# Three joints of a three-block kernel: a deferred first norm, rope angles on GpSimd, and the last norm's weights beside the last sums

## The edit

- **First norm.** `x` is loaded in two halves of its columns from the sync queue, ahead of the stream; the stream no longer waits for the constants. Of these only the first 128 columns (the identity) are needed at the start. The raw `x` is transposed as soon as its first half is there, and the scales go to where the banks are taken out, as in the later layers. Chunk 0 comes ahead of the low-rank product (`down_pe`) and of the bias vectors, which were at the very beginning. The low-rank bias, once a 17th row of the product, is now added by VectorE after scaling.
- **Angles.** The 23 small operations of the rope angles run on GpSimd at the head of the program. The sine and the exponential for `lam` run in the odd layer of block 1.
- **Last norm.** VectorE multiplies each half of `h` by the last norm's weights as soon as it is summed; after the scale is known VectorE scales tile 0 and ScalarE tile 1, and each tile is stored from its own queue.

```diff
+def set_up_sync(k):
+    x = k.a["x"].rearrange("b (t p) d -> p (b t) d", p=P)
+    k.nc.sync.dma_start(k.h[:, :, 0:512], x[:, :, 0:512]).then_inc(k.s["x_first"], 16)
+    k.nc.sync.dma_start(k.h[:, :, 512:1024], x[:, :, 512:1024]).then_inc(k.s["x_last"], 16)
 def set_up_act(A, k):
-    for dst, src in ((k.h[:, :, :], a["x"].rearrange("b (t p) d -> p (b t) d", p=P)),
-                     (k.cols[:, :], a["cols"]), (k.consts[:, :], a["consts"])):
-        A.e.dma_start(dst, src).then_inc(s["first"], 16)
+    A.e.dma_start(k.consts[:, 0:P], a["consts"][:, 0:P]).then_inc(s["first"], 16)
+    A.e.dma_start(k.cols[:, :], a["cols"]).then_inc(s["first"], 16)
+    A.e.dma_start(e.down, a["gla_down"]).then_inc(s["first"], 16)
...
+    A.e.dma_start(k.consts[:, P:N_CONST], a["consts"][:, P:N_CONST]).then_inc(s["params"], 16)
     A.e.wait_ge(s["first"], 48)
 def sync_program(k):
-    sp.wait_ge(k.s["first"], 48)
+    set_up_sync(k)
     stream_part(k, k.main, 0, part, 0)
...
 def block1_pe(T, k):
-    bias_vectors_pe(T, k)
-    norm_pe(T, k, TWO, D, hn_of(k))
+    T.e.wait_ge(k.s["x_first"], 16)
+    turn_first(T, k)
+    T.next(k.s["parts_low"], 2)
     even_pe(T, k)
 def even_pe(T, k):
+    T.e.wait_ge(k.s["x_last"], 16)
+    T.tell(first_products(T, k, None, 0), k.main.used)
+    T.chunk += 1
     down_pe(T, k, g)
-    chunk_pe(T, k, 0, TWO, after0)                 # after0: gate_pe behind tile 1
+    bias_vectors_pe(T, k)
+    chunk_pe(T, k, 1, TWO, after1)                 # after1: gate_pe behind tile 0
...                                                # sums_pe stays in chunk 2, later helpers move by one
 def block1_act(A, k):
-    norm_act(A, k, k.h_tile, TWO, D, "norm0", k.xT)
+    A.tell(A.e.copy(k.smallT[0][:, 0:128], Even(k).down), k.s["down_high"])
+    A.e.wait_ge(k.s["x_last"], 16)
+    deferred_act(A, k, "norm0", None, 0, 0, start=True)
     even_act(A, k)                                 # evac_act(..., r=r) for all 11 chunks
 def block1_dve(V, k):
-    norm_dve(V, k, k.h_tile, TWO, D, "norm0", k.xT, hn_of(k))
...
+    turn_first_dve(V, k, "norm0")
+    split_low(V, k, k.main, 0)
+    turn_last_dve(V, k, "norm0")
+    scale_h_dve(V, k)
+    split_low(V, k, k.main, 1)
     even_dve(V, k)
 def even_dve(V, k):
+    for t in range(NT):
+        ins = V.e.scalar_tensor_tensor(g.t2[:, t, :], g.z[:, t, :], scale_of(k)[:, t:t + 1], g.b_up, ALU.mult, ALU.add)
...
 def odd_act(A, k):
-    preload(A, k, ACT.Exp)
+    before_attention_act(A, k)                     # sine of the angles, then exp for lam
 def odd_dve(V, k):
     for m in range(7):
         split_low_next(V, k, c0 + m + 2)
+        if m == 1:
+            weight_dve(V, k)                       # product and sum for lam
 def block2_act(A, k):
-    before_attention_act(A, k)
     mixer_act(A, k)
 def block2_dve(V, k):
-    before_attention_dve(V, k)                     # 23 operations, then exp waited for
     mixer_dve(V, k)                                # weighed_dve, two operations, ahead of rope
 def gpsimd_program(k):
+    angles_pool(G, k)                              # the same angles on GpSimd
     block3_pool(G, k)
 def block3_dve(V, k):                              # its end
+    V.e.wait_ge(*V.next(k.s["final_loaded"], 16))
     for half in range(2):
+        cols = slice(half * 512, (half + 1) * 512)
         for t in range(NT):
             dense_out_dve(V, k, t, half)
+        V.e.wait_ge(*V.told(k.s["ffn_added"]))
+        for t in range(NT):
+            V.step(V.e.tensor_tensor(gained[:, t, cols], k.h[:, t, cols], k.wide[:, 0, cols], ALU.mult))
     r = scale_h_dve(V, k)
-    for t in range(NT):
-        V.tell(V.e.scalar_tensor_tensor(k.h[:, t, :], k.h[:, t, :], r[:, t:t + 1], k.wide[:, 0, :], ALU.mult,
-                                        ALU.mult), k.s["final_done"])
+    V.tell(V.e.tensor_scalar(k.h[:, 0, :], gained[:, 0, :], r[:, 0:1], None, ALU.mult), k.s["final_done"])
```

More of the change, by code:

```diff
@@ L115 @@
 SIGNALS = (
-    "added angled bias_loaded bias_made centred chosen_made cleared conv_high conv_low conv_made conv_z copied "
-    "counted diff down_high down_made down_ready down_split ends evac expd exped exps ffn_added ffn_made "
-    "final_done final_loaded first gained gated gated_mm gla_done gla_made gla_scored half_made heads_a "
+    "added angled angles_made bias_loaded bias_made centred chosen_made cleared conv_high conv_low conv_made "
+    "conv_z copied counted diff down_high down_made down_ready down_split ends evac expd exped exps ffn_added "
+    "ffn_made final_done final_loaded first gained gated gated_mm gla_done gla_made gla_scored half_made heads_a "
     "heads_turned heads_v idx_added idx_made index_roped kd_made ke_made kept ki_copied ki_turned kr_copied "
     "kr_turned kv_added left line_stored logged masked masked_l meta_parts meta_turned mixed mla_roped normed "
[L121 to L124, removed]
+    "ones_set out_stored outed p_loaded params parts_high parts_low plain pool_roped probs_turned prod prod_out "
+    "qk_roped reduced relu_made root route_made routed router_loaded rows_stored0 rows_stored1 scaled scored "
+    "small_made small_out soft spatial_done spatial_loaded spread squared states summed topped turned var_made "
+    "var_sq weighed wsn_ready x_first x_last xs_act xs_dve z_made z_scaled").split()
 class Kernel:
@@ L332, in parts_made @@
     T.e.wait_ge(k.s["parts_low"], T.passed[k.s["parts_low"].num])
-def pair_made(T, k, kt):
-    T.e.wait_ge(k.s["parts_low"], T.passed[k.s["parts_low"].num] - 3 + kt // 2)
 def preload(A, k, func):
     A.e.activation(k.small[0:1, 218:219], k.small[0:1, 216:217], func)
[L348 to L362, removed]
 def newton(V, k, out, var, scratch, done=None):
@@ L376, in newton @@
     V.tell(V.e.tensor_tensor(out, out, scratch, ALU.mult), V.own if done is None else done)
[L379 to L410, removed]
 def scale_of(k):
@@ L1194, in set_up_dve @@
     V.step(V.e.tensor_tensor(k.both_gains[:, 8:16], k.col_set("final2"), k.col_set("attn3"), ALU.mult))
[L1197 to L1203, removed]
 def bias_vectors_pe(T, k):
     bucket = k.logit[0:33, :, :, :].rearrange("p a t k -> p a (t k)")
-    T.e.wait_ge(k.s["params"], 96)
+    T.e.wait_ge(k.s["params"], 128)
     for kind in range(2):
@@ L1385, in __init__ @@
         self.state = k.area(3072, 3, 2 * P)
-        self.up, self.downT = k.work[0:17, 4608:4864], k.work[0:17, 4864:5120]
+        self.up, self.downT = k.work[0:16, 4608:4864], k.work[0:16, 4864:5120]
         self.attT = k.area(5120, 4, NT, P)
@@ L1389, in __init__ @@
                                      for at in (0, 512, 1024))
-        self.decay = wide[:, 1536:1544]
+        self.decay, self.b_up = wide[:, 1536:1544], wide[:, 1600:1856]
         self.down = k.proj[:, 8064:8192]
@@ L1444, in gate_pe @@
 def gate_pe(T, k, g):
-    T.e.wait_ge(*T.next(k.s["cleared"]))
     T.e.wait_ge(*T.next(k.s["down_ready"]))
@@ L1499, in even_pe, with after1, after2, after4 @@
     a = g.swa(k)
+    T.e.wait_ge(k.s["x_last"], 16)
+    T.tell(first_products(T, k, None, 0), k.main.used)
+    T.chunk += 1
     down_pe(T, k, g)
-    def after0(t):
-        if t == 1:
-            gate_pe(T, k, g)
-    chunk_pe(T, k, 0, TWO, after0)
-    chunk_pe(T, k, 1, TWO)
-    def after2(t):
-        if t == 0:
+    bias_vectors_pe(T, k)
+    def after1(t):
+        if t == 0:
+            gate_pe(T, k, g)
+    chunk_pe(T, k, 1, TWO, after1)
+    def after2(t):
+        if t == 1:
             sums_pe(T, k, g)
     chunk_pe(T, k, 2, TWO, after2)
-    def after3(t):
-        if t == 1:
+    chunk_pe(T, k, 3, TWO)
+    def after4(t):
+        if t == 0:
             T.e.wait_ge(*T.next(k.s["ke_made"]))
             Jobs(T, k, g.jobs, EVEN_BANKS).pe(T, k, range(2))
-    chunk_pe(T, k, 3, TWO, after3)
-    def after4(t):
-        if t == 1:
[L1521 to L1526, removed]
+    chunk_pe(T, k, 4, TWO, after4)
+    def after5(t):
+        if t == 0:
+            T.e.wait_ge(*T.next(k.s["cleared"]))
+            gla_scores_pe(T, k, g)
+    chunk_pe(T, k, 5, TWO, after5)
+    def after6(t):
+        if t == 1:
             gla_out_pe(T, k, g)
@@ L1565, in even_act @@
     g, s = Even(k), k.s
[L1566 to L1569, removed]
-    bias_vectors_act(A, k)
[L1571 to L1579, removed]
+    a, r = g.swa(k), scale_of(k)
+    split_high_next(A, k, 2)
+    scaled(A, k)
+    evac_act(A, k, g.pr, 0, r=r)
+    A.e.wait_ge(*A.next(s["down_made"]))
+    A.tell(A.e.copy(g.downT, k.ps[0:16, 2, 0:SEQ]), s["down_ready"])
+    bias_vectors_act(A, k)
+    split_high_next(A, k, 3)
+    A.e.wait_ge(*A.next(s["z_scaled"]))
+    A.step(A.e.activation(g.t1, g.t2, ACT.Abs))
+    A.join()
     A.step(A.e.activation(g.t1, g.t1, ACT.Exp, scale=-1.0))
@@ L1582, in even_act @@
     A.tell(A.e.activation(g.t1, g.t1, ACT.Ln, bias=1.0), s["logged"])
-    split_high_next(A, k, 3)
-    evac_act(A, k, g.pr, 1)
+    evac_act(A, k, g.pr, 1, r=r)
+    bias_rows_act(A, k)
     split_high_next(A, k, 4)
```

(124 more changed lines are left out.)

13 lines of the change are left out of this document (5 added, 8 removed).

## The computation

```python
def rmsnorm(x, g):                                  # all norms here have this form
    y = x * rsqrt(mean(x * x, axis=-1) + 1e-6)
    return y * g

def first_block(x, ...):                            # x: (1, 256, 1024), f32
    h = x
    h = h + even_layer(rmsnorm(h, norm_gain[0]), ...)   # gated linear attention + windowed attention
    h = h + odd_layer(rmsnorm(h, norm_gain[1]), ...)    # block attention
    return rmsnorm(h, final_gain)

# in even_layer: all projections are hn @ w_in (1024 x 2832); 16 of the columns are the gate's low rank
#   log_a = log_sigmoid((hn @ w_in[:, 1024:1040]) @ gla_w_up + gla_b_up) / 16

def second_block(x, positions, ...):                # layers 0 and 1
    z = rms_norm(h, ln_mix[0]) @ a_w_in
    q, k = rope_partial(q, positions), rope_partial(k, positions)   # cos, sin of position * frequency
    lam = exp(sum(lp[0] * lp[1])) - exp(sum(lp[2] * lp[3])) + 0.2
    ...                                             # attention, convolution, FFN, 8-expert MoE

def third_block(x, ...):
    ...
    h = h + swiglu(rmsnorm(h, ffn_norm_g), w_gate, w_up, w_down)
    return rmsnorm(h, final_norm_g)
```

## The kernel as it stood

| | |
|---|---|
| median of 3 executions | 2061.47 us |
| profiled execution | 2065.79 us, span 2064.3 us |
| TensorE busy | 1941.7 us (94%) |
| VectorE busy | 1404.1 us (68%) |
| ScalarE busy | 1219.7 us (59%) |
| GpSimd busy | 38.4 us (2%) |
| chain that ended last, by engine | TensorE 75%, VectorE 10%, ScalarE 6%, issue 6%, DMA 2% |
| granted TensorE clock, mean | 0.972 of full speed |

### Profiler output for the unedited kernel

How to read it: one execution, slowest core, us unless ns; L and a number is a source line. 1 busy time by engine, 2 the same in 40 slices (tenths; PEclk the granted TensorE clock), 3 DMA queues, 4 the chain that set the end, 5 groups by cost and what they waited for, 6 DMA issues and landing times.

```text
span 2064.3 us, 38388 instructions
## 1 busy us (share of the span) xinstructions
PE 1941.7 (94%) x13371; PEld 1741.9 (84%) x13371; DVE 1404.1 (68%) x2176; ACT 1219.7 (59%) x2076; POOL 38.4 (2%) x60
## 2 busy tenths in 40 slices
PE   7989879899999989999999999999999798999997
PEld 6959769799989878898988888888887697779996
DVE  5565565754456768888888888888886465655444
ACT  5435445554456567777777777777775465445443
POOL 0000000000000000000000000000000022200000
PEclk9979989999999989999999999999999899999999
DMA  8416234455546449898989898989997342125552
GB/s 288 160 62 214 92 98 138 145 174 181 178 151 210 156 142 346 312 353 306 352 304 356 301 354 308 352 305 352 325 342 278 102 155 82 62 89 166 183 183 81
DMA packets 128279, 451.10 MB, mean 219 GB/s; under 512 B 15055, under 2 KB 19824, under 8 KB 127938
## 3 DMA queue, kind: packets, MB, share of 16 engines
q1 hardware_dynamic: 119808, 436.26, 61.3%
q10 hardware_dynamic: 8386, 13.69, 2.0%
HBM read 448.82 MB, written 4.22 MB: 219 GB/s over the span
## 4 chain that ended last, share of the span: by engine, by line
PE 75%; DVE 10%; ACT 6%; issue 6%; DMA 2%; ACTq 0%; DVEq 0%; SPq 0%
PE ps L259 22%; PE ps L260 21%; PE ps L261 21%; DVE low L244 4%; ACT high L235 3%; PE ps L1071 2%; PE ps L1054 1%; DMA ring<-in_stream 1%; PE ps L2647 1%; PE ps L711 1%; PE ps L2611 1%; DVE xT_low L325 1%; PE ps L975 1%; DVE xT_low L2693 1%; DVE work L801 1%
## 5 line engine op out<-in xcount | busy, mean ns | idle before, releaser
L244 DVE TENSOR_TENSOR low<-ring,high 128x1024 fp32r<-128x1024 f32 x832 | 985.5, 1222 | 260.6 <-ACT high L235 256.1
L259 PE MATMUL ps<-high,xT_high 128*128 128x256 f32 (+1 forms) x3256 | 960.1, 295 | 33.1 <-DVE xT_low L325 14.5
L235 ACT CAST high<-ring 128x1024 fp32r<-128x1024 f32 x832 | 839.5, 1054 | 183.3 <-PE ps L261 163.1
L260 PE MATMUL ps<-low,xT_high 128*128 128x256 f32 (+1 forms) x3256 | 940.1, 289 | 0.0
L261 PE MATMUL ps<-high,xT_low 128*128 128x256 f32 (+1 forms) x3256 | 937.2, 288 | 0.0
L259 PEld LDWEIGHTS ps<-high,xT_high 128*128 128x128 f32 x3256 | 615.0, 189 | 55.5 <-DVE xT_low L325 17.0
L260 PEld LDWEIGHTS ps<-low,xT_high 128*128 128x128 f32 x3256 | 617.3, 190 | 12.0
L261 PEld LDWEIGHTS ps<-high,xT_low 128*128 128x128 f32 x3256 | 614.5, 189 | 9.3
L259 PE MATMUL ps<-high,smallT_high 128*128 128x512 f32 (+2 forms) x582 | 243.5, 418 | 11.1 <-DVE smallT_low L806 8.4
L261 PE MATMUL ps<-high,smallT_low 128*128 128x512 f32 (+2 forms) x582 | 226.1, 388 | 0.0
L260 PE MATMUL ps<-low,smallT_high 128*128 128x512 f32 (+2 forms) x582 | 225.8, 388 | 0.0
(11 more groups left out here) (335 smaller groups left out, 1179.8 us busy)
## 6 DMA issues: line engine op xcount, KB each, us to landing
ring<-in_stream SPq DMA_DIRECT2D x832, 512.0 KB, 5.5
bias_rows<-bias_line ACTq DMA_DIRECT2D x2, 1536.0 KB, 14.2
wide<-in_wide_rows ACTq DMA_DIRECT2D x5, 512.0 KB, 5.2
work<-bias_rows ACTq DMA_DIRECT2D x2, 1024.0 KB, 9.5
h<-in_x ACTq DMA_DIRECT2D x1, 1024.0 KB, 5.0
work<-bias_rows ACTq DMA_DIRECT2D x2, 512.0 KB, 5.2
out<-h ACTq DMA_DIRECT2D x2, 512.0 KB, 2.7
consts<-in_consts ACTq DMA_DIRECT2D x1, 933.0 KB, 6.5
```

What stands on the lines that cost most here:

```text
L235: A.e.copy(k.high[:, slot, cols], k.ring[:, slot, cols]).then_inc(flow.high_made, 1)
L244: V.e.tensor_tensor(k.low[:, slot, cols], k.ring[:, slot, cols], k.high[:, slot, cols].bitcast(F32), ALU.subtract).then_inc(flow.split, 1)
L259: T.e.matmul(out, x[0], w[0], start=start, stop=False, **more)
L260: T.e.matmul(out, x[0], w[1], start=False, stop=False, **more)
```

## Forecast, written ahead of the run

TensorE (94% busy) was taken to bound the kernel, so its idle time at three places counts: head 3.5, between the blocks 8 and end 1.4 us sum to 12.9, or 2048.5 us from 2061.5, range 2041 to 2056.

## Timing with the edit

The kernel needs nearly the same time, 0.43% less.

Over 20 executions each, the changed kernel takes 2054.81 us (2051.18 to 2059.16) and the one before 2063.48 us (2056.7 to 2069.5): ratio 0.9957, 95% interval 0.9948 to 0.9965, or 8.7 us less. 12.9 us were forecast. The median of 3 from which the forecast counted (2061.47) lay 2.0 us under that of 20.

A forecast was written before the change was run, and what follows sets the result against it.

The forecast's parts named there:

- The pause: Between the blocks: angles gone, the split starts at 293.1 and TensorE resumes 7.1 us earlier; counted 8 us with the clock.
- spared low clock: Behind TensorE's pause between the blocks: the shorter pause should save about 1 us of low clock, within the 8 us.
- The head: First norm deferred, so chunk 0 no longer waits for norm and constants in series; counted 3.5 us.
- chunk 0 can start once its split is made: At the head: chunk 0 starts at about 13 us instead of 23.20 and ends near 21 instead of 29.35.
- the start of chunk 1: At the head: near 26 us, after low-rank product and bias vectors, instead of 29.35 plus the gate's 1.12.
- The bias vectors and the fuller ScalarE: At the head: bias vectors' 2.72 us, formerly in idle time, now count; already full ScalarE gets two evacuations for one.
- could hand back: At the sums of the gates: full ScalarE, with two evacuations for one, could lose a microsecond or two of the gain.
- the feared stall at the gates' sums: Strongest counter-case: late first chunks and serial gate chain on full ScalarE stall TensorE some 14 us more, giving 2063 us.
- The end: Last norm: 2.48 us for two tiles become one tile on each of two engines side by side; counted 1.4 us.
- the two stores start together: At the kernel's end: both tiles' stores start at the same time, part of the 1.4 us counted there.
- the band that had been given 0.25: Whole kernel: time within 0.5% of the kernel before, chance 0.25; faster by over 0.5% had 0.73, slower 0.02.

## Review

### Why the prediction was right in direction and about 4 us too high

The main cause of the gain is the shorter pause of TensorE between block 1 and block 2: 3.19 us where it was 10.38. With only the rope angles, their sine and the exponential of the weight moved away from there, and the first norm and the end left as they were, the kernel took 2054.04 us against 2062.93 of the kernel before. With everything else changed and only that put back, it took 2062.37.

- **The pause (forecast 8 us; 7.95 us in one pair of traces, 7.3 on average).** VectorE's small operations began at 293.05 us, its next split at 300.22, and TensorE stood for 10.38 us on that split. The forecast said that the split would follow the rewriting of `h` at once and that TensorE would resume 7.1 us earlier. The pause fell to 3.19 us, 7.19 less. The forecast added a microsecond for a spared low clock. In the changed kernel's profiled execution it is there (over the first 5.4 us behind the pause the granted clock is 1.00 instead of 0.58), but that is luck: in four other traces the same pause of 3.2 us was followed by 0.68 three times and by 0.50 once. On average the stretch from the last half sum ahead of the pause to the first in the next block (a half sum is VectorE's adding of 512 columns to `h`) became 7.3 us shorter, which is the pause and no more. The forecast also spoke of VectorE alone. In the kernel before, VectorE's chain was done at 297.48; then ScalarE took the sine, loaded a table, took the exponential and made its half of the next split (from 299.16), and VectorE's split waited for that. With the sine and the exponential put back on ScalarE behind the double norm, and nothing else, the pause was 4.81 us. So 5.6 of the 7.2 us came from VectorE's operations and 1.6 from the table loads, and the 7.1 us were reached only because the change moved both. The Trainium skill, page "ScalarE: Activation LUTs", section "What ACT_TABLE_LOAD costs", puts a switch of tables at about 1.28 us of loading and 1.38 us of draining, 2.66 in all. The loading agrees. The draining doesn't show here: two loads, a sine and an exponential took 2.94 us together (290.65 to 293.59).

- **The head, up to the gates' sums in the third chunk of the first layer's weights (forecast 3.5 us; 1.3 us at the gates' sums in one pair of traces, 0.9 on average).** This is the step that failed: "chunk 0 can start once its split is made, at about 13 us by my estimate, and ends near 21", where chunk 0 is the first of the streamed weights and its split the making of `high` and `low`. It ended at 23.7. Its products took the 8 us that the forecast gave them, but the first started at 15.45: the split was ready only at 14.57, and four transposes stood between. The forecast also set the start of chunk 1 (near 26) against 29.35 plus the gate's 1.12, as if the gate's product were gone; it takes 1.13 us at 31.01, half a chunk later. Like for like the forecast lead was 29.35 - 26, or 3.4 us, and chunk 1 began at 27.95, 1.4 us ahead.

  Two things were left out. First, the wait for small inputs did not get shorter: 64 KB of low-rank weights, issued at 1.69 us beside x and the stream, landed at 8.40, later than all constants had before (8.22). With the stream held back they were there at 7.1, but the split of chunk 0 then began 2.6 us later; that order only moves the wait. Second, the order on TensorE: the last eight transposes stand behind the wait for chunk 0's split, four of them behind twelve products too, so that they ended near 19 us though both halves of x had landed by 6.8 us (issued by 1.26, 5.5 under way at most). With them ahead of that wait chunk 0 was done at 22.06 in one trace and at 22.83 in another, and the lead at the gates' sums was 3.0 and 2.2 us.

  The lead of the new head does not show in the time by itself: with the head and the end changed and the angles back in their old place, the kernel took 2062.37 us against 2062.93, a ratio of 0.9995 (0.9981 to 1.0008). Nor does it show at a later mark, the even layer's last half sum: 164.44 and 164.82 us in two traces with the old head, 164.18, 165.18 and 165.24 in three with the new one. The stretches at the lower clock fall differently in each execution (the mean from 125 to 145 us is 0.63 to 0.83 in the traces here) and move such a mark by a microsecond. Whether the lead is lost behind the sums or only hidden by that is not shown.

- **The bias vectors and the fuller ScalarE.** That the bias vectors now count was right, with 1.46 us instead of the 2.72 they took in the idle time. Neither the microsecond or two that ScalarE "could hand back" nor the feared stall at the gates' sums came: TensorE shows no wait there, and from the gate's product to the last group of the sums it is 11.84 us in both kernels.

- **The end (forecast 1.4 us; 0.57 us).** The scaling did end 1.4 us sooner behind the last matmul. The missing term is the stores: "the two stores start together" was counted as if each kept its own duration. From the first store's issue to the end it took 3.96 us before and 4.00 us after, so the gain is only what the first store gained, about 0.6 us. The Trainium skill, page "DMA: Bandwidth & Descriptors", section "Issuing engines are not separate DMA queues", says that transfers issued from different engines run on the same 16 DMA engines and interleave. The trace agrees: the second store took 3.6 us instead of 2.8, and for two microseconds the DMA engines were busy without a break in either kernel.

The parts of the one pair of traces add up to 1.3 + 7.95 + 0.57, or 9.8 us; the means over all traces to 0.9 + 7.3 + 0.6, or 8.8, against 8.7 us in the medians. The time lies in the stated range of 2041 to 2056 us, near its upper end. It is 6.3 us over the 2048.5: 4.2 because the gain was smaller, and 2.0 because the median of 3 executions from which the forecast counted lay that much under the median of 20. The chance of 0.73 for more than 0.5% was too high: 8.7 us of 2063.5 is 0.42%, just inside the band that had been given 0.25. The threshold was 10.3 us, and a sum of 12.9 us of which 4.5 (the head and the spared low clock) were estimates did not bear that chance.

### What to carry to other kernels

Price a change by the pause of the bound engine that it shortens, and follow every engine in that pause: moving VectorE's operations away was worth 5.6 us of it, and the full 7.2 came only because ScalarE's table loads left as well. When work is brought forward on an in-order engine, check what each instruction stands behind: eight transposes whose data had long landed stood behind a wait for something else. Moving them ahead in the two places where this held made the gain 13.3 us instead of 8.7, and the larger part of that lay in a layer that the change had not touched. Spreading the two last stores over two queues did not shorten them, because together they kept the DMA engines busy; only the earlier start of the first counted. And read a small lead in more than one trace of a kernel: here one pair gave 1.3 us where five traces gave 0.9, and a mark in the trace moved by about a microsecond from execution to execution.

### What the runs showed of the hardware

- After pauses of the same length (3.19 to 3.22 us in five traces) TensorE's granted clock over the next 5.4 us was 1.00 once, 0.68 three times and 0.50 once, with 44, 32 and 25 matmuls done. After 10.38 us it was 0.58 and 0.56. The length of the pause alone did not decide it.
- At the head of the changed kernel the rows give a granted clock of 1.00 from 14.5 to 19 us, while its first twelve products took 2.7 us (15.45 to 18.16), as many as take 1.45 us at the pace of the low-rank product (24 in 2.9 us). The pace of the matmuls is the better witness there.
- GpSimd did the angles in parallel and out of the way, but took 0.2 to 1.1 us for operations of 16 columns that VectorE did in 0.17. The four that took over a microsecond (23.41 to 27.96 us in the changed kernel) all ran while VectorE made `low` of two chunks (23.22 to 27.85); the same four took 0.21 to 0.27 us before.
